# First attention: the product with the values stands ahead of the turn of the newest probabilities

### Which function is being tuned?

```
def one_block(args):
    i, qi = args
    start = i * BLOCK
    kb = lax.dynamic_slice_in_dim(kp, start, 2 * BLOCK, axis=1)
    vb = lax.dynamic_slice_in_dim(vp, start, 2 * BLOCK, axis=1)
    sc = jnp.einsum('bqhgd,bkhd->bhgqk', qi, kb).astype(jnp.float32) * ATTN_SCALE
    ...
    sc = jnp.where(mask, sc, NEG_INF)
    sc = jnp.concatenate([sc, jnp.broadcast_to(sink, sc.shape[:-1] + (1,))], axis=-1)
    p = jax.nn.softmax(sc, axis=-1)[..., :-1]
    return jnp.einsum('bhgqk,bkhd->bqhgd', p.astype(vb.dtype), vb)
```

### What was edited?

In each step TensorE multiplies with the values of unit s-3 in part 1 and turns the probabilities of unit s-2 in part 2. The order on the other engines is the same. The banks of the six are claimed in the new order: scores, scores, values, turn, turn.

```
                 for part in range(3):
                     if part == 0 and s < len(units):
                         scores(s)
-                    if part == 1 and 0 <= s - 2 < len(units):
+                    if part == 1 and s >= 3:
+                        values(s - 3)
+                    if part == 2 and 0 <= s - 2 < len(units):
                         turn_probabilities(s - 2)
-                    if part == 2 and s >= 3:
-                        values(s - 3)
                     while filled < (3 * s + part + 1) * 4 * CHUNKS // parts:
                         next(fill)
                         filled += 1
```

### Where does the old version spend its time?

One profiled execution on the slowest core, in us unless ns is written; L12 is line 12 of the kernel. 1 busy time (PEld: TensorE's weight loads), 2 busy tenths in 40 slices (PEclk: granted clock), 3 DMA queues, 4 the chain that ended last, 5 costly groups with the idle time before them and its releaser, 6 DMA issues.

```text
span 2360.6 us, 27397 instructions
## 1 busy us (share of the span) xinstructions
PE 2228.0 (94%) x11057; PEld 1914.9 (81%) x11057; DVE 1520.5 (64%) x2411; ACT 978.0 (41%) x1418; POOL 608.6 (26%) x337
## 2 busy tenths in 40 slices
PE   6999998999899999999999999999979887999998
PEld 5756887889899989989888888888868666888887
DVE  4574335799998888846767777877864564332333
ACT  4453333333348989933333333323342533322322
POOL 2000002335553444524434443443220011000000
PEclk8999999999999999999999999999989998999999
DMA  3102233226457999988788888999622102323232
GB/s 150 54 18 70 95 118 110 85 90 196 134 163 265 353 342 349 345 304 307 297 300 308 321 322 300 359 354 356 231 99 93 59 1 81 107 89 107 90 103 76
DMA packets 127551, 448.65 MB, mean 190 GB/s; under 512 B 9408, under 2 KB 58688, under 8 KB 98752
## 3 DMA queue, kind: packets, MB, share of 16 engines
q1 hardware_dynamic: 31536, 225.46, 26.8%
q0 software_dynamic: 36864, 134.23, 15.6%
q10 hardware_dynamic: 59024, 87.20, 10.4%
HBM read 403.86 MB, written 42.99 MB: 189 GB/s over the span
## 4 chain that ended last, share of the span: by engine, by line
PE 64%; DVE 21%; ACT 8%; DMA 4%; issue 2%; POOL 1%; ACTq 0%; POOLq 0%; SPq 0%; DVEq 0%
PE bank L463 20%; PE bank L465 20%; PE bank L464 20%; ACT hot_w L1273 2%; DVE low L1541 2%; ACT staged L1288 2%; DMA row_normed<-in_u_experts,row_i 2%; ACT high L1036 2%; DVE hot L1917 1%; DMA raw<-in_v_experts 1%; DVE top_i L1780 1%; PE bank L613 1%; DVE resid L1832 1%; DVE key_score L1782 1%; DVE top_i L1786 1%
## 5 line engine op out<-in xcount | busy, mean ns | idle before, releaser
L1541 DVE TENSOR_TENSOR low<-raw,high 128x2048 fp32r<-128x2048 f32 x183 | 421.0, 2305 | 496.3 <-ACT high L1036 494.8
L463 PE MATMUL bank<-xt_high,high 128*128 128x384 f32 (+1 forms) x1752 | 643.3, 367 | 27.9 <-POOL xt_low L2257 18.0
L464 PE MATMUL bank<-xt_low,high 128*128 128x384 f32 (+1 forms) x1752 | 630.0, 360 | 0.0
L465 PE MATMUL bank<-xt_high,low 128*128 128x384 f32 (+1 forms) x1752 | 629.4, 359 | 0.0
L1036 ACT ACTIVATE high<-raw 128x2048 fp32r<-128x2048 f32 x211 | 402.2, 1912 | 276.6 <-DMA raw<-in_weights 128.2
L463 PEld LDWEIGHTS bank<-xt_high,high 128*128 128x128 f32 x1752 | 334.0, 191 | 68.5 <-issue 35.4
L465 PEld LDWEIGHTS bank<-xt_high,low 128*128 128x128 f32 x1752 | 333.6, 190 | 28.0
L464 PEld LDWEIGHTS bank<-xt_low,high 128*128 128x128 f32 x1752 | 333.9, 191 | 26.4 <-issue 0.2
L463 PE MATMUL bank<-high,weight_high 128*128 128x512 f32 x768 | 299.4, 390 | 3.6 <-DVE weight_low L1958 3.6
L464 PE MATMUL bank<-low,weight_high 128*128 128x512 f32 x768 | 299.0, 389 | 0.0
L465 PE MATMUL bank<-high,weight_low 128*128 128x512 f32 x768 | 299.0, 389 | 0.0
(11 more groups left out here) (262 smaller groups left out, 3177.2 us busy)
## 6 DMA issues: line engine op xcount, KB each, us to landing
raw<-in_weights SPq DMA_DIRECT2D x83, 1024.0 KB, 4.8
raw<-in_u_tiles SPq DMA_DIRECT2D x64, 1024.0 KB, 7.6
raw<-in_v_experts SPq DMA_DIRECT2D x64, 1024.0 KB, 7.5
expert_gates<-staged ACTq DMA_DIRECT2D x12, 2048.0 KB, 11.7
gate_in<-expert_gates ACTq DMA_DIRECT2D x32, 768.0 KB, 10.8
spilled_hidden<-hidden ACTq DMA_DIRECT2D x20, 768.0 KB, 8.1
hidden<-spilled_hidden ACTq DMA_DIRECT2D x20, 768.0 KB, 10.0
resid<-in_x SPq DMA_DIRECT2D x4, 512.0 KB, 6.6
```

The costliest lines, as they stand in the source:

```text
L463: T.matmul(o, l[0], r[0], start=first, stop=False)
L464: T.matmul(o, l[0], r[1], start=False, stop=False)
L465: return T.matmul(o, l[1], r[0], start=False, stop=last)
L1541: V.tensor_tensor(low_items[n % RING][:, :], raw_items[n % RING][:, :], high_items[n % RING][:, :].bitcast(F32), ALU.subtract).then_inc(*u ...
```

### What were the times without the change?

| what | before |
|---|---|
| median of 3 runs | 2361.73 us |
| the profiled execution: its own time, its span | 2362.29 us, 2360.6 us |
| TensorE, VectorE, ScalarE busy over the span | 94%, 64%, 41% |
| mean granted clock of TensorE | 0.976 of full speed |
| chain that ended last, by engine | PE 64%, DVE 21%, ACT 8%, DMA 4% |
| the first attention in the span | about 89 to 200 us |
| one step near 155 us: scores, turn, values, one fill chunk (PE) | 1.99, 1.09, 1.93, about 0.9 us |
| the same step on VectorE: probabilities, mask, maximum, ot_low | 1.14, 1.28, 1.22, 0.68 us |
| the same step on ScalarE: two copies together, ot_high | 1.09, 0.59 us |
| waits for the probabilities (DVE score L1671) in 82 to 202 us | PE 8.4 us (9 times), PE's weight loads 13.8 us (13 times) |

### Faster or slower?

New time over old: 0.9967, so close to no change.

The median fell from 2360.85 us (10 runs, 2358.2 to 2368.1) to 2353.86 us (10 runs, 2352.26 to 2357.99): 7.0 us less, a ratio of 0.9967 with a 95% interval of 0.9957 to 0.9977. (The 2361.73 us further up is the median of the first three of the ten.) A second timing gave medians of 2361.58 us (19 runs) and 2352.43 us (10 runs) and a ratio of 0.9970 (0.9959 to 0.9980); the ratio is estimated from all the runs and is not the quotient of the two medians, which is 0.9961. The profiled execution took 2355.11 us, its span is 2353.3 us. The work is the same: PE is busy 2228.4 us where it was 2228.0 us.

A forecast was written before the change was run, and what follows sets the result against it. The prediction took first-attention steps as bounded by almost never idle TensorE and, close by, a loop through probabilities and values. It summed 1 us (middle) and 5.6 us (drain) to 6.6 us, giving 2355.0 us, 8 in 10 between 2350.5 and 2360.5.

The forecast's parts named there:

- The loop: First attention: the older unit's product with the values, 1.93 us, leaves the loop and runs while the probabilities are awaited.
- The drain's size: Drain, no scores left: last spacings 5.3, 6 and 2.4 us instead of 6.6, 8.2 and 4.5, together 5.6 us.
- The loop that is left: First attention, turn to turn after the change: turn, copy, ot_high, ot_low, small sums and probabilities, near 5.2 us.
- The clock: Drain: part of the 5.6 us gain is clock, the granted clock having averaged 0.88 there; no separate size given.
- The middle: Middle of the stage: TensorE's own work of about 6.4 us a step stays; 1 us gained from short waits.
- nothing is won at the split: Item split at 133 us: path runs turn, copy, split, maximum, not through values; no gain but perhaps some clock.
- To the end: From this stage to the kernel's end: the chain of waits carries the gain through, 6.6 us in all.
- The way it could have been slower: Turns behind 1.93 us of values delay copies, splits, maximum; four steps paying fully give 2369.4 us; slower by over 0.3%: 0.07.

### Why was the prediction right, and where its sum was off?

Some words for what follows. ot_high and ot_low are the two halves of a unit's output: ScalarE writes the first and VectorE the second, and both read the bank that holds the product with the values. The middle of the stage runs from the first scores to the last unit's scores, the drain from there to the up projection; in the drain TensorE has no scores left. The turn is TensorE's transposing of a unit's probabilities.

**The loop.** The prediction said that the probabilities of a unit waited, by way of ot_high and ot_low, for the product with an older unit's values, and that the swap takes this product out of the loop. This is shown, and it is the main cause. The stage became 8.9 us shorter (102.2 instead of 111.1 us), 6.5 us of it in the drain, and the median of the whole fell by 7.0 us. ScalarE's wait for the product fell from 23.0 us to 1.5 us. With TensorE's order left as it was and VectorE alone told to empty the older bank after the next probabilities, the turns of the drain moved just as close (4.3 to 4.4 us apart, before 6.6 and 8.2 us), the stage took 105.1 us and the kernel's ratio was 0.9974. With the new order in the last three steps alone the stage lost 5.8 us, with the new order in the first sixteen steps alone 2.9 us.

The Trainium skill, "PSUM — Partial Sum Buffer", section "Engine vs sequencer instructions", says that the queues of ScalarE and VectorE are strict FIFO and that TensorE's matmuls start in program order. The trace agrees. Before the change VectorE stood idle for 6.04 us in front of an ot_low, although the exponents that the next probabilities need had been done since 183.46 us; those probabilities came right behind it:

```profile
183.26 0.20 ACT L1104 ACTIVATE head_stat<-head_stat 128x4 f32<-128x4 f32 x1
...
189.68 0.68 DVE L1680 TENSOR_TENSOR ot_low<-bank,ot_high 64x512 fp32r<-64x512 f32 x1 [6.04 <-ACT ot_high L1118]
...
190.67 1.14 DVE L1671 TENSOR_SCALAR score<-score,head_stat 128x256 f32<-128x256 f32 x4
```

**The drain's size.** For the three last spacings (turn to turn, turn to turn, turn to last product) the prediction expected 5.3, 6 and 2.4 us instead of 6.6, 8.2 and 4.5: 5.6 us less. Measured are 4.49, 4.54 and 1.93 us: 8.3 us less. This is the mis-sized term, for three reasons. The loop that is left was put at 5.2 us, but the terms given for it (turn, copy, ot_high, ot_low, small sums, probabilities) add up to 4.94 us. They lay turn and copy end to end (1.1 + 1 us), while the first copy starts after the first four of eight transposes, 0.69 us behind the start of the turn; with that, 4.54 us is reached. And the second spacing had been taken longer than the first, for which no reason was given, and it is not.

**The start of the drain.** The sum left out that the first of these turns now stands behind a product: from the last scores to it passed 4.58 us instead of 2.77. These 1.8 us are why the drain as a whole gave 6.5 us and not 8.3.

**The clock.** The prediction counted part of the drain's gain as clock. Before, the granted clock in 184 to 189 us was 0.66, so that this stretch lay mostly at the lower level of 1.2 GHz. TensorE had waited 2.04 us from 181.65 us on; a product then took 2.97 us instead of 1.93 us. Extra matmuls put into the waits brought it back to 1.93 us and made the drain 1.7 us shorter, with the turns still 6.58 us apart. So about 1.7 us of the 6.5 us are clock, and about 4.8 us the order: the drain with the extra matmuls took 24.2 us and that of the change 19.4 us, both at a granted clock of 1.00. The Trainium skill, "TensorE: Matmul & The Clock Gate", section "What's actually happening", says that a hardware block sets the clock by how busy TensorE has been recently; that the clock stayed at 1.00 when the waits were filled agrees in kind. But the fall is not certain: a second wait of 2.02 us in the same drain brought none (the next product took 1.93 us), and with the new order in the first sixteen steps alone TensorE waited 2.75 and 2.04 us in the drain and the clock stayed at 1.00.

**The middle.** One microsecond was forecast up to the drain, since TensorE was busy 21.79 of 22 us. Up to the last scores it gave 2.3 us: 1.4 us before the item split at 133 us (where ScalarE and VectorE divide a block of weights into halves), 0.1 us across it and 0.8 us behind it. That nothing is won at the split, where the path runs through copy, split and maximum, was right. The same sixteen steps without the drain's change won 1.0 us there: the granted clock was low for longer behind the split (a product of values took 3.68 us, with the whole change 2.59 us).

**To the end.** The prediction passed the stage's gain through undiminished. In the two profiles the lead was 8.7 us at the up projection, about 12 us at the end of the expert weights, 10.5 us at the first score product of the second attention, 8.7 us at its last, and 7.3 us at the end of the span. Those score products span 89.2 and 89.1 us in the two profiles of the change and 87.4 us before, with a granted clock of 0.92 instead of 0.94. The kernel with extra matmuls in the waits, which changes the stage by only 1.7 us, also had 89.2 us, and the four others 87.1 to 87.8 us. Whether the change has a part in this slower course, or only the moment at which the second attention starts, is open. It is not shown either that the later stages kept less than the stage gave: the ratio's interval of 0.9957 to 0.9977 is 5.4 to 10.2 us, which holds both the forecast 6.6 us and the stage's 8.9 us, and in the second timing the medians differ by 9.2 us. (The prediction's total of 2355.0 us should read 2355.1: 2361.73 less 6.6.) So it is partly luck that 6.6 us forecast and 7.0 us measured lie so close: the stage gave 2.3 us more than was added up, and the whole is not measured finely enough to tell the two apart.

**The way it could have been slower.** The prediction named one: the later turn delays copies and the splits behind them. The turn ahead of the split did come 1.2 us later (133.02 instead of 131.82 us), but TensorE's idle time around the split stayed the same (4.40 us in one wait, before 1.84 and 2.52 us), because the product of values now fell into the time in which VectorE makes the probabilities. The next scores came 1.4 us earlier (147.34 instead of 148.72 us).

### What carries over to other kernels?

In a pipeline of in-order engines, follow the loop from one instance of a step to the next, not only the idle time of the busiest engine: work of an older unit on which the next late result depends, through the emptying of a bank, belongs ahead of the wait, or the emptying belongs behind the next urgent step. Here such a loop cost little where the busiest engine had other work in each step (2.3 us in sixteen steps) and much in the last three, where part of the work is missing (6.5 us); look at the drain by itself. A gain of a few microseconds in one stage is best measured between two points with equal work between them, since a long stage behind it can scatter by as much (here 5 us).

### What did the runs show of the hardware?

The granted clock can fall after a wait of 2 us: in 184 to 189 us of the kernel before it was 0.66, and a product of values took 2.97 instead of 1.93 us, a fill matmul 0.63 instead of 0.40 us. It need not: the next wait of that kernel, 2.02 us, brought no fall, nor did waits of 2.75 and 2.04 us in the kernel with the new order in the first sixteen steps alone. A fall behind the item split came in every profile (a granted clock of 0.67 to 0.80 over 133 to 145 us), and its length varied: the product there took 3.06 us before, 2.59 us with the whole change and 3.68 us with its first sixteen steps alone. Transposes slow down with it: before, eight took 1.97 us there and 1.09 us elsewhere.

ScalarE's copy of a half-filled turn can start early: it began 0.69 us after the first of eight transposes, which take 1.09 us together, as each half fills a bank of its own.

The expert stage of about 1510 us differed by 5.3 us and by 5.0 us between two profiles of one and the same kernel.
